# Turning the decode rows of a differential attention with both maps kept apart up to the values

### Which function is being tuned?

```python
def probs(qa, ka):
    s = jnp.einsum("bqhd,bkhd->bhqk", qa, ka, preferred_element_type=jnp.float32) * scale + bias
    return jax.nn.softmax(jnp.where(mask, s, NEG_INF), axis=-1)

a = probs(q[..., :DA_HALF], k[..., :DA_HALF]) - lam * probs(q[..., DA_HALF:], k[..., DA_HALF:])
return jnp.einsum("bhqk,bkhd->bqhd", a.astype(v.dtype), v)
```

### What does the change do?

The weighted sum of the two maps is no longer taken by the turning matmul. VectorE scales all 576 columns of the decode rows in place, TensorE turns them as five plain transposes of 128 columns, ScalarE copies 128 columns a block instead of 64, the value matmuls carry both maps through as 128 columns, and VectorE adds the two halves of the result when it copies it out. The fourth head of each half has a third buffer of probabilities, so that its bias and maxima wait for an earlier turn and stand ahead of the third head's `da_combine`; the steps of `z_tile` are spread in another way, and the split of the following weight unit (`next_hi`, `next_lo`) comes later.

```diff
+        def p_at(h):
+            return D_P3 if h % HB == HB - 1 else D_P + PW * (h % 2)
...
-                    act.copy(wk(D_AT + 384, 256), ps[:, b + 1, 0:256])
-                    act.copy(wk(D_AT + 640, 64, slice(0, 64)), ps[0:64, b + 1, 256:320]).then_inc(at_copied, 1)
+                    act.copy(wk(D_AT + 384, 512), ps[:, b + 1, :])
+                    act.copy(wk(D_AT + 896, P, slice(0, DEC)), ps[0:DEC, b, 384:512]).then_inc(at_copied, 1)
...
                 da_exps(h0 + 2)
-                next_hi(U_Z + 4 * (3 * hf + 3))
                 da_copy(h0 + 1)
                 da_exps(h0 + 3)
                 da_copy(h0 + 2)
+                next_hi(U_Z + 4 * (3 * hf + 3))
                 da_copy(h0 + 3)
...
-                    dve.wait_ge(at_ready, h - 1)
+                    dve.wait_ge(at_ready, h - 2 if h % HB == HB - 1 else h - 1)
...
-                    if h >= 2:
-                        dve.wait_ge(at_ready, h - 1)
-                    dve.tensor_scalar(wk(D_DG + 64 * (h % 2), 64), tab[:, C_STACK:C_STACK + 64], st[:, 19:20], None,
+                    dve.tensor_scalar(wk(p + 768, KEYS), wk(p + 768, KEYS), st[:, 19:20], None,
                                       ALU.mult).then_inc(rows_ready, 1)
...
-                    dve.tensor_copy(wk(D_QT + T * (h % HB), T), ps[:, 4 * hf + 2 + h % 2, 0:T]).then_inc(o_copied, 1)
+                    at, o = D_QT + T * (h % HB), ps[:, 4 * hf + 2 + h % 2, :]
+                    dve.tensor_copy(wk(at + SEQ, DEC), o[:, SEQ:SEQ + DEC]).then_inc(o_split, 1)
+                    dve.tensor_copy(wk(at, SEQ), o[:, 0:SEQ])
+                    dve.wait_ge(o_split, h + 1)
+                    dve.tensor_tensor(wk(at + SEQ, DEC), wk(at + SEQ, DEC), o[:, SEQ + DEC:SEQ + 2 * DEC],
+                                      ALU.add).then_inc(o_copied, 1)
...
                 da_combine(h0 + 1)
+                bias_and_max(h0 + 3)
                 da_combine(h0 + 2)
-                bias_and_max(h0 + 3)
                 copy_o(h0)
+                da_combine(h0 + 3)
+                copy_o(h0 + 1)
                 next_lo(U_Z + 4 * (3 * hf + 3))
-                da_combine(h0 + 3)
-                for h in range(h0 + 1, h0 + HB):
-                    copy_o(h)
+                copy_o(h0 + 2)
+                copy_o(h0 + 3)
...
-                    for kt in range(5):
-                        rows = P if kt < 4 else DEC
-                        ins = pe.matmul(ps[0:rows, 4 * hf + 1, 64 * kt:64 * kt + 64], wk(p + 768 + P * kt, rows),
-                                        wk(D_DG + 64 * (h % 2), 64), start=True, stop=True)
-                    ins.then_inc(at_ready, 1)
+                    for kt in range(4):
+                        pe.transpose(ps[:, 4 * hf + 1, P * kt:P * kt + P], wk(p + 768 + P * kt, P), ident)
+                    pe.transpose(ps[0:DEC, 4 * hf, 384:512], wk(p + 768 + PAST, DEC), ident).then_inc(at_ready, 1)
...
-                        pe.matmul(out[:, SEQ:T], wk(D_CV + UC * kt + hd, P), wk(D_AT + 384 + 64 * kt, 64),
+                        pe.matmul(out[:, SEQ:SEQ + P], wk(D_CV + UC * kt + hd, P), wk(D_AT + 384 + P * kt, P),
...
-                    pe.matmul(out[:, SEQ:T], wk(D_VTOK + 2 * UC + hd, P, new), wk(D_AT + 640, 64, new),
+                    pe.matmul(out[:, SEQ:SEQ + P], wk(D_VTOK + 2 * UC + hd, P, new), wk(D_AT + 896, P, new),
...
                 da_transpose(h0)
+                z_tile(3 * hf + 3, 0, 0, 2)
                 da_scores(h0 + 2)
-                z_tile(3 * hf + 3, 0, 0, 6)
                 da_values(h0)
                 da_scores(h0 + 3)
+                z_tile(3 * hf + 3, 0, 2, 5)
                 da_transpose(h0 + 1)
-                z_tile(3 * hf + 3, 0, 6, 10)
+                z_tile(3 * hf + 3, 0, 5, 8)
                 da_values(h0 + 1)
+                z_tile(3 * hf + 3, 0, 8, 10)
                 da_transpose(h0 + 2)
                 z_tile(3 * hf + 3, 0, 10, 13)
                 da_values(h0 + 2)
```

More of the change, by code:

```diff
@@ L109 @@
 F_GS, F_H, F_SQ, F_ACC, F_V, F_T = 6144, 7424, 8704, 9984, 11264, 11584
-D_QT, D_KT, D_VTOK, D_CKT, D_CV, D_P, D_AT, D_DG, D_CST, D_O0 = (
-    0, 1280, 2560, 4096, 6144, 8192, 10880, 11584, 12160, 14208)
+D_QT, D_KT, D_VTOK, D_CKT, D_CV, D_P, D_AT, D_P3, D_CST, D_O0 = (
+    0, 1280, 2560, 4096, 6144, 8192, 10880, 11904, 12160, 14208)
 D_VT, D_KTOK, D_O1, D_QD = D_CST, D_P, D_P, D_CST + 1280
@@ L225, in build @@
         o_ready = sem("o_ready")
+        o_split = sem("o_split")
         o_copied = sem("o_copied")
@@ L744, in da_exps @@
             def da_exps(h):
-                p = D_P + PW * (h % 2)
+                p = p_at(h)
                 exps(h, lambda a, w: wk(p + a, w), p, DA_SCALE)
@@ L1174, in bias_and_max @@
                     dve.wait_ge(tab_in, 16)
-                p, b = D_P + PW * (h % 2), scores_half(h // HB)
+                p, b = p_at(h), scores_half(h // HB)
                 s8 = -SLOPES[h] / DA_SCALE
```

### What did one profiled run look like?

How to read it: one execution, slowest core, us unless ns; L and a number is a source line. 1 busy time by engine, 2 the same in 40 slices (tenths; PEclk the granted TensorE clock), 3 DMA queues, 4 the chain that set the end, 5 groups by cost and what they waited for, 6 DMA issues and landing times.

```text
span 2401.0 us, 36550 instructions
## 1 busy us (share of the span) xinstructions
PE 2390.2 (100%) x16131; PEld 2355.4 (98%) x16131; DVE 1181.0 (49%) x912; ACT 815.3 (34%) x716; POOL 119.9 (5%) x58
## 2 busy tenths in 40 slices
PE   9999999999999999999999999999999999999999
PEld 8999999999999999999999899999999999999998
DVE  5444444444444446556585357444444444444445
ACT  5232323232232235343533434232323232323224
POOL 0000000000000001000000002000000000000000
PEclk9999999999999999999999999999999999999999
DMA  7444444444444444535354134444444444444442
GB/s 236 143 156 142 155 145 152 146 151 149 148 153 144 154 143 142 191 94 186 94 144 138 36 117 146 141 157 141 156 143 154 143 154 145 152 148 149 150 147 80
DMA packets 192455, 345.96 MB, mean 144 GB/s; under 512 B 10695, under 2 KB 33742, under 8 KB 192398
## 3 DMA queue, kind: packets, MB, share of 16 engines
q1 hardware_dynamic: 188784, 336.29, 42.5%
q0 software_dynamic: 2288, 7.60, 0.9%
q10 hardware_dynamic: 1326, 1.23, 0.2%
HBM read 339.45 MB, written 5.65 MB: 144 GB/s over the span
## 4 chain that ended last, share of the span: by engine, by line
PE 98%; DVE 1%; ACT 1%; DMA 0%; issue 0%; POOL 0%; DVEq 0%; ACTq 0%; POOLq 0%
PE ps L1418 31%; PE ps L1419 31%; PE ps L1420 31%; PE ps L1635 0%; PE ps L1523 0%; PE ps L1915 0%; PE ps L1641 0%; PE ps L1862 0%; PE ps L1668 0%; DVE work L1044 0%; ACT work L736 0%; PE ps L1822 0%; PE ps L1614 0%; PE ps L1684 0%; PE ps L1830 0%; PE ps L1827 0%
## 5 line engine op out<-in xcount | busy, mean ns | idle before, releaser
L1418 PE MATMUL ps<-mov_hi,w_hi 128*128 128x320 f32 x3568 | 1108.4, 311 | 1.0 <-DVE w_lo L1122 0.6
L1419 PE MATMUL ps<-mov_lo,w_hi 128*128 128x320 f32 x3568 | 1103.8, 309 | 0.0
L1420 PE MATMUL ps<-mov_hi,w_lo 128*128 128x320 f32 x3568 | 1103.8, 309 | 0.0
L926 DVE TENSOR_TENSOR w_lo<-raw,w_hi 128x2048 fp32r<-128x2048 f32 x312 | 715.1, 2292 | 736.3 <-ACT w_hi L543 736.1
L543 ACT CAST w_hi<-raw 128x2048 fp32r<-128x2048 f32 x312 | 595.3, 1908 | 1417.6 <-PE ps L1420 1416.5
L1418 PEld LDWEIGHTS ps<-mov_hi,w_hi 128*128 128x128 f32 x3568 | 670.6, 188 | 3.6 <-issue 1.6
L1419 PEld LDWEIGHTS ps<-mov_lo,w_hi 128*128 128x128 f32 x3568 | 670.8, 188 | 0.4
L1420 PEld LDWEIGHTS ps<-mov_hi,w_lo 128*128 128x128 f32 x3568 | 670.6, 188 | 0.0
L1418 PE MATMUL ps<-h_hi,w_hi 128*128 128x320 f32 x1488 | 461.4, 310 | 0.0
L1419 PE MATMUL ps<-h_lo,w_hi 128*128 128x320 f32 x1488 | 461.3, 310 | 0.0
L1420 PE MATMUL ps<-h_hi,w_lo 128*128 128x320 f32 x1488 | 461.3, 310 | 0.0
(11 more groups left out here) (222 smaller groups left out, 765.4 us busy)
## 6 DMA issues: line engine op xcount, KB each, us to landing
raw<-in_ffn_w_up SPq DMA_DIRECT2D x88, 1024.0 KB, 5.0
raw<-in_ffn_w_down SPq DMA_DIRECT2D x88, 1024.0 KB, 5.0
raw<-in_ffn_w_gate SPq DMA_DIRECT2D x87, 1024.0 KB, 5.0
raw<-in_w_in SPq DMA_DIRECT2D x28, 1024.0 KB, 5.4
raw<-in_w_out SPq DMA_DIRECT2D x16, 1024.0 KB, 5.1
raw<-in_mla_w_uq SPq DMA_DIRECT2D x12, 256.0 KB, 4.0
raw<-in_w_in SPq DMA_DIRECT2D x4, 640.0 KB, 4.1
work<-in_x_prompt SPq DMA_DIRECT2D x8, 256.0 KB, 7.5
```

What stands on the lines that cost most here:

```text
L926: dve.tensor_tensor(w_lo[:, n % SPLIT_SLOTS, :], raw[:, n % RAW_SLOTS, :], w_hi[:, n % SPLIT_SLOTS, :].bitcast(F32), ALU.subtract).then_in ...
L1418: pe.matmul(out, w[0], x[0], start=first, stop=False)
L1419: pe.matmul(out, w[0], x[1], start=False, stop=False)
L1420: return pe.matmul(out, w[1], x[0], start=False, stop=last)
```

### How long did it take before?

| what | before |
|---|---|
| time, median of 3 (lowest to highest) | 2402.86 us (2402.68 to 2403.53) |
| profiled execution: its own time, its span | 2402.86 us, 2401.0 us |
| granted TensorE clock, mean | 0.999 |
| PE busy (share of the span) | 2390.2 us (100%) |
| PE weight load busy | 2355.4 us (98%) |
| DVE busy | 1181.0 us (49%) |
| ACT busy | 815.3 us (34%) |
| chain that ended last, by engine | PE 98%, DVE 1%, ACT 1% |

### Faster or slower?

The kernel needs nearly the same time, 0.19% less.

| what | before | after |
|---|---|---|
| time, median of 21 runs each | 2402.85 us (2401.91 to 2403.53, and one run of 3319.97) | 2398.12 us (2397.62 to 2399.13) |
| ratio of after to before, 95% interval | | 0.9981 (0.9976 to 0.9987) |
| profiled execution: its own time, its span | 2402.86 us, 2401.0 us | 2398.37 us, 2396.5 us |
| granted TensorE clock, mean | 0.999 | 0.998 |
| PE busy, records | 2390.2 us, 16131 | 2385.7 us, 16091 |

The kernel became 4.7 us faster (2402.85 - 2398.12), near the lower end of the forecast range (2397.7). The 40 missing records of TensorE are five in each of eight turns.

The account below looks back on a forecast made before the run. TensorE was taken to bound the kernel, busy 2390.2 of 2401.0 us. Work saved and new waits summed as -4.8 + 2.4, about -2.4 us, to 2400.5 us; range 2397.7 (no new wait) to 2402.9 us (waits eat the gain).

Parts of the forecast that it names:

- sum of work: TensorE work saved by the change: 0.55 to 0.64 us a head, 4.4 to 5.1 us over eight heads, entered as -4.8.
- Turn, 0.55 to 0.64 us saved a head: TensorE's turning of decode rows: ten records, 1.19 us, become five plain transposes, about 0.55 us.
- Values cost nothing more: TensorE's value matmuls: 128 columns take 0.11 us a record, 64 columns 0.12 us, so the wider values add 0 us.
- VectorE's lateness, 2.4 us in waits: Scaling 0.45 us longer a head: TensorE waits 0.2 to 0.3, then 0.5 us at each of two turns, 1.2 a half.
- The old wait of 0.6 us: TensorE's only wait for this attention in the changed stretch before the change: 0.6 us, for the copy of turned rows.
- The later split of the next weight unit still ends ahead of its use: Split of the next weight unit, placed later: should still end ahead of its use; no size given.
- Sum, 2400.5 us, within 0.2% the likeliest: Whole kernel: -4.8 + 2.4, about -2.4 us; chances 0.14 faster by over 0.2%, 0.81 within, 0.05 slower by over 0.2%.

### Why the prediction's sum of work held, in part by luck, and its waits were too large

The main cause of the gain is less work on TensorE that the new order keeps from turning into waits. The decode turn fell from ten records, 1.19 us, to five, 0.46 us, in each of eight heads, and the values grew by 0.11 us a head: 8 x (0.73 - 0.11) = 5.0 us of work. The attention stretch (from the first half's first decode scores to the second half's sums of squares) became 4.0 us shorter, 161.03 to 157.03 us, so on balance 1.0 us went into waits. With the old turn kept and only the order and the third buffer changed, the stretch lost 0.75 us, a wait at the third head's values that was there before. Against that stand 1.1 us for VectorE's longer scaling and, as what is left, about 0.6 us for ScalarE's wider copies.

Neither part alone does it. With the plain turn alone, two buffers and the old order, the kernel took 2402.84 us against 2402.61 us before; with the order and the third buffer alone 2401.85 us. The attention stretch lost 0.1 us and 0.75 us in these, and 4.0 us with both. In the old order the third head's values stand behind a chain that TensorE's savings don't shorten (the fourth head's bias on VectorE, its exponentials on ScalarE, then the copy); with the plain turn TensorE only waited 1.77 us there instead of 0.29. Two parts of the new order are shown to be needed: with two buffers in the new order it was 2400.96 us, with the projection steps at their old places 2400.86 us (before: 2402.76 us in both), and each showed a wait of 1.0 to 1.4 us a half at the third head's turn. The order of VectorE's and ScalarE's work was not put back alone.

Step by step:

- *Turn, 0.55 to 0.64 us saved a head*: right in kind, a little small; 0.73 us measured. The last of the five transposes was followed after 0.02 us by the next matmul.
- *Values cost nothing more*: missed by 0.11 us a head. The prediction compared the mean spacing of 64 columns (0.93 / 8) with one pair of 128; over the eight records on cached keys 128 columns took 0.98 us, and it left out the two records over the new keys, which grew from 0.36 to 0.42 us. The two errors, 1.0 us too little for the turn and 0.9 us too little for the values over eight heads, nearly cancelled: 4.8 us was forecast and 5.0 us came. That is luck.
- *VectorE's lateness, 2.4 us in waits*: the term that was mis-sized. With only 64 columns scaled the attention stretch was 1.1 us shorter than with all 576 (the median 0.3 us); by the rows TensorE lost about 0.1, 0.25 and 0.2 us at the first three turns of a half, where 0.2 to 0.3, 0.5 and 0.5 were forecast. The scaling was put at 0.7 us, 0.45 us more than before, without saying how 0.7 came from the 0.55 us of two instructions over 384 columns; it took 0.51. By length, the means are 0.248 us for 64, 0.280 for 128, 0.353 for 256 and 0.514 for 576 columns: a fixed part and about 0.5 ns a column, so 0.27 us more and not 0.45. The forecast for the first turn was off in its own terms as well: in the kernel before TensorE began it 0.30 us after VectorE's rows were ready, which leaves 0.15 us of 0.45 as a wait. The Trainium skill (VectorE: DVE Perf Modes, "Mode 2×_2P — use both read ports for one tensor") says that a float32 operation with one tensor source in SBUF can give two results a cycle. The trace agrees in the ratio: 0.5 ns a column here beside 1.1 ns for the combination of two tensors (0.346 us at 128, 0.485 us at 256 columns).
- *ScalarE's copies*: not in the sum, though they carry 128 columns a block. The two of the decode rows took 0.59 and 0.26 us where they had taken 0.38 and 0.21. At six of the eight heads the last copy now ends only 0.05 us ahead of the values' first weight load, and the values' first four records take 0.75 us instead of 0.65. In the same order of work the old turn had a stretch of 160.28 us and the plain turn with 64 columns scaled one of 155.91: 4.4 us of the 5.0, so about 0.6 us are lost here. No run put the copies back alone, so this price is read from rows and a difference.
- *The old wait of 0.6 us*: the sum didn't credit its going. The order and the third buffer alone took it away and made the attention stretch 0.75 us shorter.
- *The later split of the next weight unit still ends ahead of its use*: right; no wait for it shows in this stretch.
- *Sum, 2400.5 us, within 0.2% the likeliest*: 2398.12 us came, at the edge of that band. With 1.0 us of waits on balance instead of 2.4 the sum would have been 2399.1 us.

What stays open: the medians moved by 4.7 us and the attention stretch by 4.0. In the profiled pair the remainder lies in the start, where the code is the same; there single profiles differ by up to 1.3 us. That this scatter also explains the medians is likely and not shown; over all seven kernels timed against the one before, medians and stretch differ by up to 0.7 us.

### What carries over to other kernels?

On an engine that is busy all the time, work taken out counts only as far as the other engines' chains can come earlier with it: look for the wait of 0.3 us that is already there, and follow back what stands ahead of it before counting the saving. A shorter stage needs a buffer and an order that let the other engines start earlier as well; test both halves of such a change apart. To cost a wider instruction take the slope between two lengths, not the time of several instructions.

### What did the runs show of the hardware?

A transpose of float32 leaves one record where a float32 matmul leaves two, and its records follow each other after 0.11 us, those of a matmul with 64 or 128 moving columns after 0.12 us; halving the records shortened the turn (1.19 to 0.46 us), though the moving columns doubled, from five times 64 to five times 128. A wait of up to 0.3 us need not show as idle time of TensorE: the weight loads showed 1.3 us ahead of five turns where the matmuls showed 0.1. Nor need a wait be long to cost time: where the values' first weight load started with its matmul and not 0.15 us ahead of it, the first four records took 0.75 us instead of 0.65.
